# Norm statistics as rows: ones as 32-column weights in place of the squares as weights

**Profile.** One profiled execution on the slowest core, in us unless ns is written; L12 is line 12 of the kernel. 1 busy time (PEld: TensorE's weight loads), 2 busy tenths in 40 slices (PEclk: granted clock), 3 DMA queues, 4 the chain that ended last, 5 costly groups with the idle time before them and its releaser, 6 DMA issues.

```text
span 1676.5 us, 25959 instructions
## 1 busy us (share of the span) xinstructions
PE 1635.8 (98%) x9530; PEld 1388.5 (83%) x9530; DVE 1100.1 (66%) x1730; ACT 769.0 (46%) x1277; POOL 640.8 (38%) x328
## 2 busy tenths in 40 slices
PE   6999999999999999999999999999999999999997
PEld 4888888778888888888888887888878888888887
DVE  6978777889875575776245775778776753353356
ACT  5656766662443312332133434666664542343243
POOL 0458562310042243333432317765332244444442
PEclk9999999999999999999999999999999999999999
DMA  9511000045132243343334422100113233233232
GB/s 393 205 60 39 26 26 26 26 147 205 51 120 94 101 143 118 116 136 131 122 113 138 151 101 89 39 27 26 39 39 113 76 103 104 95 100 99 90 100 89
DMA packets 44509, 168.24 MB, mean 100 GB/s; under 512 B 4736, under 2 KB 4736, under 8 KB 42496
## 3 DMA queue, kind: packets, MB, share of 16 engines
q1 hardware_dynamic: 41760, 158.08, 28.3%
q10 hardware_dynamic: 2656, 8.91, 1.4%
HBM read 161.73 MB, written 5.24 MB: 100 GB/s over the span
## 4 chain that ended last, share of the span: by engine, by line
PE 73%; DVE 3%; issue 1%; POOL 1%; ACT 1%; DMA 1%; DVEq 0%; SPq 0%; ACTq 0%
PE ps L1412 22%; PE ps L1413 22%; PE ps L1414 22%; PE ps L1544 2%; PE ps L1558 2%; PE ps L1577 1%; PE ps L1578 1%; DVE sqsum L2424 1%; POOL w_lo L1287 0%; POOL p_sb L1334 0%; DMA c_mid<-c_spill_d 0%; DMA w_raw<-w_d 0%; DVE nb L2637 0%; DVE junk_mid L2348 0%; PE ps L1378 0%
## 5 line engine op out<-in xcount | busy, mean ns | idle before, releaser
L1287 POOL TENSOR_TENSOR w_lo<-w_raw,w_hi 128x1024 fp32r<-128x1024 f32 x175 | 443.5, 2537 | 821.8 <-ACT w_hi L1882 786.4
L1412 PE MATMUL ps<-h_both,w_hi 128*128 128x512 f32 (+1 forms) x1592 | 563.1, 354 | 5.9 <-DVE h_both L2459 4.5
L1413 PE MATMUL ps<-h_both,w_hi 128*128 128x512 f32 (+1 forms) x1592 | 554.8, 349 | 0.0
L1414 PE MATMUL ps<-h_both,w_lo 128*128 128x512 f32 (+1 forms) x1592 | 554.2, 348 | 0.0
L1412 PEld LDWEIGHTS ps<-h_both,w_hi 128*128 128x128 f32 x1592 | 301.4, 189 | 51.7 <-issue 10.8
L1414 PEld LDWEIGHTS ps<-h_both,w_lo 128*128 128x128 f32 x1592 | 301.3, 189 | 39.2
L1413 PEld LDWEIGHTS ps<-h_both,w_hi 128*128 128x128 f32 x1592 | 301.8, 190 | 36.2 <-issue 0.2
L1882 ACT ACTIVATE w_hi<-w_raw 128x1024 fp32r<-128x1024 f32 x188 | 198.5, 1056 | 195.1 <-PE ps L1414 169.3
L1412 PE MATMUL ps<-a_hi,w_hi 128*128 128x512 f32 (+1 forms) x552 | 191.6, 347 | 1.2 <-DVE a_lo L2852 1.2
L1413 PE MATMUL ps<-a_lo,w_hi 128*128 128x512 f32 (+1 forms) x552 | 191.3, 347 | 0.0
L1414 PE MATMUL ps<-a_hi,w_lo 128*128 128x512 f32 (+1 forms) x552 | 191.0, 346 | 0.0
(11 more groups left out here) (189 smaller groups left out, 2390.5 us busy)
## 6 DMA issues: line engine op xcount, KB each, us to landing
w_raw<-w_d SPq DMA_DIRECT2D x188, 512.0 KB, 3.5
ada_b<-ada_d SPq DMA_DIRECT2D x56, 512.0 KB, 4.3
ada_first<-first_d SPq DMA_DIRECT2D x8, 1024.0 KB, 19.6
ada_lead<-ada_d SPq DMA_DIRECT2D x12, 512.0 KB, 5.0
ada_mid<-ada_d SPq DMA_DIRECT2D x12, 512.0 KB, 6.1
x_sb<-x_d SPq DMA_DIRECT2D x2, 1536.0 KB, 12.7
x_sb<-x_d ACTq DMA_DIRECT2D x1, 3072.0 KB, 11.9
x_spill_d<-x_sb ACTq DMA_DIRECT2D x1, 2048.0 KB, 7.5
```

The source lines that it names most:

```text
L1287: nc.gpsimd.tensor_tensor(w_lo[:, c % RING, :], w_raw[:, c % RAW, :], w_hi[:, c % RING, :].bitcast(f32), ALU.subtract).then_inc(w_lo_done, 1)
L1412: nc.tensor.matmul(out, lh, rh, start=first, stop=False)
L1413: nc.tensor.matmul(out, lh, rl_, start=False, stop=False)
L1414: return nc.tensor.matmul(out, ll, rh, start=False, stop=last)
```

**Old kernel.**

- time, median of 3 runs: 1680.82 us (1678.64 to 1682.31)
- span of the profiled execution: 1676.5 us (no separate time is given for it)
- TensorE matmul busy: 1635.8 us, 98%
- VectorE busy: 1100.1 us, 66%
- ScalarE busy: 769.0 us, 46%
- GpSimd busy: 640.8 us, 38%
- mean granted TensorE clock: 0.994
- chain that ended last: TensorE 73%, VectorE 3%, issue 1%

**Reference program.**

```python
def rmsnorm(x, g):
    xf = x.astype(jnp.float32)
    y = xf * lax.rsqrt(jnp.mean(xf * xf, axis=-1, keepdims=True) + EPS)
    return y.astype(x.dtype) * g

hx = modulate(rmsnorm(x_lat, g_attn[l]), sh1x, sc1x)        # then mixing, residual
hx = modulate(rmsnorm(x_lat, g_ffn[l]), sh2x, sc2x)         # then channel sub-layer, residual
...
return rmsnorm(x_lat, g_final)
```

**Modification.** The sum over partitions had sqsum (128x128) as weights and one column of ones moving, so that the sums of 128 tokens came out as one column, a token on each partition. Now 32 columns of ones are the weights and 128 columns of sqsum move: the sums of 128 tokens come out as rows, the same in 32 partitions, and block n of 128 tokens has partitions 32n to 32n+31. Root and reciprocal act on these 64 or 128 rows of 128 columns (one buffer for each part) in place of 128 rows of 2 or 4 columns. The spread had a column of factors, broadcast, as weights and the identity moving; now it has a column of the identity, broadcast, as weights, which picks row 32n, and the rows of factors moving. The first norm (j = 0) is left as it was.

```diff
+    row_sd = [place(f"row_sd{i}", [P, P], f32, R_O + 22 * KB + 1024 * i) for i in range(2)]
+    row_r = [place(f"row_r{i}", [P, P], f32, R_O + 22 * KB + 1024 * i + 512) for i in range(2)]
...
                 for n, t in enumerate(range(t0, t1, P)):
-                    mm = nc.tensor.matmul(ps[:, bank, n:n + 1], sqsum[:, t:t + P], ones[:, 0:1],
+                    mm = nc.tensor.matmul(ps[n * QUAD:(n + 1) * QUAD, bank, 0:P], ones[:, 0:QUAD], sqsum[:, t:t + P],
                                           start=True, stop=True)
                 mm.then_inc(ss_done, 1)
 
             def part_spread(j, i):
 
                 _, t0, t1 = parts_of(j)[i]
-                spread_stats(("norm", j, i), t0 // P, [(spread_at(j, i), n * P) for n in range((t1 - t0) // P)])
+                pe.wait_ge(scales_done, stat_index(("norm", j, i)) + 1)
+                rows = (t1 - t0) // P * QUAD
+                for n in range((t1 - t0) // P):
+                    pick = ident[0:rows, n * QUAD:n * QUAD + 1].broadcast_to([rows, P])
+                    nc.tensor.matmul(ps[:, spread_at(j, i), n * P:(n + 1) * P], pick, row_r[i][0:rows, :],
+                                     start=True, stop=True).then_inc(spread_done, 1)
...
             def part_sd(j, i):
                 _, t0, t1 = parts_of(j)[i]
-                stats_sd(("norm", j, i), (stats_at(j, i), 0, t0 // P), (t1 - t0) // P, D)
+                rows = (t1 - t0) // P * QUAD
+                act.wait_ge(ss_done, stat_index(("norm", j, i)) + 1)
+                A(row_sd[i][0:rows, :], ps[0:rows, stats_at(j, i), 0:P], ACT.Sqrt, bias=eps[0:rows, :], scale=1.0 / D) \
+                    .then_inc(sd_done, 1)
...
             def part_scales(j, i):
                 _, t0, t1 = parts_of(j)[i]
-                stats_scales(("norm", j, i), t0 // P, (t1 - t0) // P)
+                rows = (t1 - t0) // P * QUAD
+                dve.wait_ge(sd_done, stat_index(("norm", j, i)) + 1)
+                V.reciprocal(row_r[i][0:rows, :], row_sd[i][0:rows, :]).then_inc(scales_done, 1)
```

**Outcome.** Change in run time: +0.18%.

The changed kernel takes 1683.17 us (median of 16 runs, 1682.1 to 1686.57) against 1680.87 us (1677.92 to 1682.84); the ratio is 1.0018, 95% interval 1.0011 to 1.0025, that is 3.0 us (1.8 to 4.2) slower.

What follows compares the result with a forecast made beforehand. Almost the whole span was taken as bound by TensorE, with a chain across engines around the four later norms and at the end; 0.7 + 0.8 + 1.2 - 1.2 = +1.5 us gave 1682.3 us, range 1679.8 to 1685.8.

Steps and rivals of the forecast that it cites:

- The end: After the last norm, where nothing overlaps the chain: reciprocal +0.78, root +0.10, sums about 0.2 less, spread unchanged; about +0.7 us.
- The wait behind the first channel norm: First part of that norm, where TensorE waits 2.17 us for VectorE's h_both: the longer reciprocal shows there, +0.8 us.
- The cheaper sums: TensorE's 36 more sum instructions, each up to 0.06 us cheaper: at most 2 us, perhaps 1.2 us of it counting.
- The rest: The other inner parts of the four later norms: much of the longer reciprocal falls into slack; +1.2 us for all.
- The sum: All terms for the whole kernel: 0.7 + 0.8 + 1.2 - 1.2 = +1.5 us, below 0.1%.
- The other side: All eight reciprocals (0.78 us each) and roots fully on the path, sums returning nothing: about 1688 us; slower given 0.19.

**Why the prediction was right in direction and range, and too small.**

The change made the kernel 3.0 us slower (ratio 1.0018, 1.0011 to 1.0025; medians 1680.87 and 1683.17 us). The prediction said 1.5 us slower, 1682.3 us in a range of 1679.8 to 1685.8, and the median lies inside it. The main cause is the one that it named: the reciprocal. VectorE's reciprocal goes by columns, not by partitions (on 128 columns 0.945 us with 64 partitions and 0.95 with 128); with the factors as rows it has 128 columns instead of 2 or 4 and takes 0.945 us in place of 0.17, at each of eight places. The old kernel with nothing changed but one more reciprocal of 112 columns ahead of each of these eight is 1.0020 (1.0010 to 1.0030) times as long, within the noise as much as the whole change; the changed kernel with a copy in place of the reciprocals is 1.0007 (0.9998 to 1.0015). That the long reciprocals alone cost about as much as the change is no sign that nothing else happens: two other effects, each about 1 us in TensorE's stretches, have opposite signs (cheaper sums, and pauses around weights of 64 rows). The clock does not explain the difference: among executions at a mean granted clock of 0.994, the kernel before took 1679.95 us (mean of 24) and the changed kernel 1683.23 (mean of 8).

- **The end.** Said: +0.7 us, from a reciprocal of 0.95, a root of 0.36 and cheaper sums. Measured: the stretch from the sums to the first output grew from 2.42 to 3.11 us, with a reciprocal of 0.94, a root of 0.36 and sums 0.19 cheaper. Interpolating between the reciprocals on 2 and on 256 columns gave the size right. That the last spread ran at about half the full clock in both of these executions (0.52 and 0.50) is chance: at the full clock it takes half a microsecond less, and the difference would have been another with the clocks unlike.
- **The wait behind the first channel norm.** Said: +0.8. TensorE's wait there for h_both, the normalised input of the next products, went from 2.17 to 2.68 us, and to 2.72 with the longer reciprocals alone. The mechanism holds; the size was 0.5. The second mixing norm has a wait of the same kind, 1.02 to 1.64 us, that the prediction had lumped into the rest. There the reciprocal is the smaller part: with the longer reciprocals alone this wait is 1.21 us. In the changed kernel TensorE also came to it earlier, since the sums ahead of it had become 0.54 us cheaper; in the changed kernel and in the one with longer reciprocals alike, the wait ended 0.2 us later than before, with times counted from a point ahead of this norm.
- **The cheaper sums.** Said: TensorE gets back 1.2 us in the seven inner parts. Measured: 0.99 us, from 8.65 to 7.66. But the prediction had priced them by the instruction, and they go by the part: in a stream of products eight sum instructions take 0.79 us and four take 0.77, where the old ones took 1.13 and 0.69. So the two parts with four blocks of 128 tokens saved 0.35 and 0.54, and two of those with two blocks lost 0.09 each. The fixed cost is seen on both sides: the 32-column weights begin to load 0.20 us behind the last product's start (with 128 columns: together with it), and TensorE's loading stands idle for 0.20 us before the next product's weights. Nor did all of the 0.99 reach the time, as the wait at the second mixing norm shows.
- **The rest, where the prediction failed.** It put the other inner parts at +1.2 us because much of the reciprocal would fall into slack, and said that the spread stays as it is. The seven inner spreads (all but the one at the end), with their waits, cost 3.6 us more (6.21 to 9.80). In the second part of the second mixing norm alone TensorE's stretch grew by 1.17 us, because there the spread's weights had waited 0.26 us for the reciprocal already, and now wait 1.24; with the longer reciprocals alone this stretch grew by 0.71. And the spread does not stay: two blocks give only 64 rows of factors, hence weights of 64 rows, around which TensorE does not load ahead. With copies in place of the reciprocals this costs 0.39 us at each of four places, and in the changed kernel 1.1 us of the seven (9.80 against 8.66 with weights of 128 rows).
- **The sum.** Summed over the stretches around the four norms, in the one pair of profiled executions, the change costs 4.06 us (0.89, 0.99, 0.87, 1.31), where the prediction had 1.5. The measured terms (0.69 and 0.51 us, 0.62 at the second wait, 3.59 for the spreads, less 0.99) make 4.42; of the difference, 0.20 came back at a third wait for h_both, in the second channel norm, which fell from 0.47 to 0.27 us. All runs say 3.0 (1.8 to 4.2).
- **The other side.** The prediction's case of 1688 us, with every microsecond of reciprocal on the path and nothing returned, did not come: the sums gave some of their time back, and much of the reciprocal did fall into slack (with the longer reciprocals alone, two of the seven inner spreads did not grow and four grew by only 0.03 to 0.25 us).

The Trainium skill, page "TensorEngine Tiling (Array Packing)", section "Key Properties", says that changing the tiling mode drains TensorE. The traces agree: weights of 64 rows among weights of 128 cost 0.39 us more in place, and the loss is gone with 128 rows; the traces show the late loads and not their reason. How the engine decides when to load weights ahead was not tried.

Open: with the pauses taken away but the reciprocal kept, the time did not fall (1.0023, 1.0015 to 1.0032, against 1.0018), although the spreads got 1.1 us shorter; that is less than what these runs can tell apart. At one place the trace shows where a gain went: in the second channel norm the first spread got 0.20 us shorter (1.18 to 0.98), and the wait for h_both behind it grew by 0.21 (0.27 to 0.48). What the 32-column sums are worth by themselves was not tried.

**What to carry to other kernels.**

A statistic per token is cheap for VectorE as a column and dear as a row: the reciprocal was paid by the elements along the free axis, so turning 128x2 into 64x128 made it 5.7 times as long (0.166 to 0.945 us); that the rows hold each factor 32 times over did not matter, as 64 and 128 partitions cost nearly the same (0.945 and 0.95 us). Before slack is counted on, look at each wait behind the lengthened instruction in its engine's queue, not only at its direct reader. And when a matmul gets weights of another shape among full ones, count the loads that can no longer run ahead, 0.2 us on either side here, beside the matmul's own time.

**What the hardware showed unexpectedly.**

A copy on VectorE can be held up beside a GpSimd instruction where the reciprocal was not. In the changed kernel with a copy in place of each reciprocal, seven of the eight copies are like this one of 0.22 us, and none of the seven overlaps a GpSimd instruction:

```profile
1663.03 0.22 DVE L2447 COPY row_r<-sm 64x128 f32<-64x128 f32 x1 [1.23 <-ACT row_sd L1906]
```

but the one in the first part of the second mixing norm takes 1.95 us and ends 0.09 us behind a GpSimd subtraction that had begun before it (the weights of 128 rows make no difference: with them too the copy at this place took 1.94 us and ended 0.08 us behind the subtraction):

```profile
983.36 1.95 DVE L2447 COPY row_r<-sm 128x128 f32<-128x128 f32 x1 [1.17 <-ACT row_sd L1906]
...
982.84 2.38 POOL L1289 TENSOR_TENSOR w_lo<-w_raw,w_hi 128x1024 fp32r<-128x1024 f32 x1 [15.10 <-ACT w_hi L1889]
```

The reciprocal took 0.945 to 0.954 us at all eight places of the changed kernel, at this one too, where it ran (984.48 to 985.44) inside a GpSimd subtraction of 2.39 us that began at 983.97.

The last four matmuls of the final spread take 1.23 us before and 1.22 after, at a granted clock of 0.52 and 0.50 (the level of 1.2 GHz), after TensorE had waited 1.49 us, done the short sums and waited again (0.55 and 1.44 us); in the kernel with the copies, after waits of 1.48 and 0.72 us, they take 0.71 us at 1.00 (2.4 GHz), and so they do in the old kernel with longer reciprocals, after waits of 1.49 and 1.26. So the length of the waits alone does not decide it. Half a microsecond at the end thus hangs on the clock of the single execution. So does the start: among the five profiled executions of the other kernels, the shift against the kernel before, already at 426 us and ahead of everything that the kernels do differently, is 0.3 to 4.4 us, more than the change is worth, and only the growth of the shift from stage to stage shows the change.
